# Block transposes on VectorE for gathered expert rows, with empty places left out of the row transfers

## The chip, the cores and the metric

One core of one Trainium2 chip runs the whole program. The metric is the device time of one execution in microseconds (us). Lower is better.

## The reference, cut to what matters

Two transformer blocks follow each other; the change concerns the routed experts at the end of the second. Each of 512 tokens is sent to 4 of 32 experts, which makes 2048 rows, and each row goes through its expert's gate, up and down matrices (all 1024 x 1024, f32).

```python
def routed_experts(x, w_router, b_router, w_gate, b_gate, w_up, b_up, w_down, b_down):
    ...
    top_vals, top_idx = lax.top_k(logits, TOP_K)
    gates = jax.nn.softmax(top_vals, axis=-1).astype(x.dtype)
    ...
    def expert_block(args):
        xb, e = args
        gt = jnp.minimum(xb @ w_gate[e] + b_gate[e], SWIGLU_LIMIT)
        up = jnp.clip(xb @ w_up[e] + b_up[e], -SWIGLU_LIMIT, SWIGLU_LIMIT)
        hid = gt * jax.nn.sigmoid(SWIGLU_ALPHA * gt) * (up + 1.0)
        return hid @ w_down[e] + b_down[e]

    y_rows = lax.map(expert_block, (x_rows, block_e)).reshape(n_rows, D)
    out = jnp.zeros((T + 1, D), x.dtype).at[row_tok].add(y_rows * row_gate[:, None])[:T]
```

## The kernel before, in words

The program runs in stages, each a block in which the five engines have their own instruction streams and meet by semaphores. The first 1200 us are the first block, the second block's token mixer and the router. `stage_route` then computes on chip which token stands in which place of which slot, and `stage_experts` runs the experts.

A **slot** is 64 places (`CAP`) of one expert. An expert with more than 64 rows has two slots. With these inputs there are 45 slots, so 45 x 64 = 2880 places for 2048 rows; the other 832 places are empty. For an empty place the lists hold token 0 and gate 0. Slots run in the order of a table that mixes experts of two slots and of one, five experts to a round; later in this program a round is seven slots.

`stage_experts` is a loop over slots, written out by hand for each engine in `body(i, first)`. What it does for slot i:

- **Gather.** The normed tokens lie in DRAM as `h_halves`, two half rows of 512 per token. GpSimd (`gather`, L2556 to L2559) copies the slot's column of row numbers, adds a small `tick` that orders things, and issues one indirect DMA of 128 half rows of 2 KB into `slot_x`. There is one such buffer, so `gather(i+1)` waits for `x_turned` of slot i.
- **Turn.** TensorE turns `slot_x` in four 128 x 128 transposes into a PSUM bank (`turn_x`, through the helper `turn`, L2670). ScalarE copies the bank twice, to `slot_xT_gate` and to a tile for up (L2601, L2604).
- **Products.** TensorE (L2700) makes 16 matmuls for gate, 16 for up and 16 for down; the trace shows each as two records. They stand in this order in the body of slot i: first half of gate(i), `turn_up(i-1)`, `turn_x(i+1)`, second half of gate(i), down(i-1), `turn_gate(i)`, up(i). Down needs `hT`, the hidden rows, that VectorE makes in `hidden` (L2798, L2800, L2805) after `turn_up`.
- **Result and store.** VectorE multiplies down's bank by the gates (`result`, L2813, `y_ok`), then does `gate(i)` (L2789 to L2793). ScalarE's queue issues two plain stores of 64 half rows each into `expert_rows` in DRAM (`store`, L2625). `result` of the next slot waits for them (`y_out`).
- **Weights.** SyncE issues 1 MB loads, four for each matrix of each expert (`load`, L2432), as soon as the chunk that they overwrite is used. Gate has a spare place in the ring, from which ScalarE moves it (L2636). A chunk of any matrix is one contiguous megabyte: partition p of chunk c holds two rows of the matrix that lie together.

All weights are read once per expert: 12.58 MB. At the end GpSimd gathers every token's four rows from `expert_rows` (L2585), and they are summed. The last two slots are taken from SBUF. A choice whose row is not in `expert_rows` reads a row of zeros, so ScalarE's queue zeroes the rows from 2048 to 4096 during the first block's feed-forward, in 16 stores of 512 KB (L1453).

Of the kernel before, what the change touches and what calls it, by code (L numbers as in the profile page):

```python
# [15 lines left out]
P = 128  # L16
# [29 lines left out]

SLOT = 4096
# [1331 lines left out]
def stage_ffn(nc, A, G):  # L1379


    with ExitStack() as ctx:
# [52 lines left out]
        @block.sync  # L1435
        def _(sp):
            sp.wait_ge(out.y_done, T)
            ln.load(sp)
            G.W.upto(sp, G.W.index[("q2",)] + RING)
            sp.wait_ge(G.y_zeroed, 16 * (-(-(LIST - EXPERTS) * CAP // P)))  # L1440
# [276 lines left out]
def stage_second(nc, A, G):  # L1717
# [4 lines left out]
    with ExitStack() as ctx:  # L1722
# [37 lines left out]
        def _(sp):  # L1760
# [14 lines left out]
            for t in range(T):  # L1775
                sp.wait_ge(ln.ready, t + 1)
                sp.dma_start(G.h_dram[2 * t * P:2 * (t + 1) * P, :].rearrange("(p h) n -> p (h n)", h=2),
                             G.X[:, t, :]).then_inc(G.h_out, 16)
# [237 lines left out]
        def _(dve):  # L2016
# [5 lines left out]
            nc.vector.tensor_scalar(G.tok2[:], G.tok[:], 2.0, None, ALU.mult)  # L2022
# [3 lines left out]
            nc.vector.tensor_scalar(G.upper[:], G.tok[:, 0:1], float(CAP), None, ALU.is_ge)  # L2026
# [154 lines left out]
def stage_route(nc, A, G):  # L2181
# [14 lines left out]
    iota, rank, steps, tok, tok2, upper, place = G.iota, G.rank, G.steps, G.tok, G.tok2, G.upper, G.place  # L2196
# [17 lines left out]
    G.late_tiles += [slothot[:, 4 * n:4 * n + 4].rearrange("p a b s -> p (a b s)") for n in range(4)]  # L2214
    nrow = sb("slots_row", [P, E])
# [31 lines left out]
    def _(pool):  # L2247
        pool.wait_ge(G.h_out, 16 * T)
# [3 lines left out]
        nc.gpsimd.indirect_dma_start(X.xg[:], None, G.h_dram[:, :], bass.IndirectOffsetOnAxis(X.ids[:, 0:1], 0))\  # L2252
# [52 lines left out]
    def _(dve):  # L2305
        step = chain(dve, q["step"])
        nc.vector.memset(new[:, 0:1], 0.0)
        step(nc.vector.tensor_copy(idxf[:], idx[:, :, 0:TOP_K]))
# [84 lines left out]
        dve.wait_ge(q["list_done"], 1)  # L2393
        nc.vector.tensor_copy(G.slot_gates[:], ps[:, 3, LIST:2 * LIST])
        nc.vector.tensor_scalar(G.slot_place[:], ps[:, 3, 0:LIST], 0.5, None, ALU.mult).then_inc(place_list_ok, 1)
        nc.vector.tensor_scalar(G.slot_tokens[:], ps[:, 3, 0:LIST], upper[:, 0:1], None, ALU.add).then_inc(list_ok, 1)
# [8 lines left out]
class Experts:  # L2405
# [7 lines left out]
    def __init__(self, nc, ctx, A, G):  # L2413
# [7 lines left out]
        self.xg = ctx.enter_context(nc.sbuf_tensor("slot_x", [P, HALF], F32))  # L2421
# [34 lines left out]
def stage_experts(nc, A, G):  # L2456
# [319 lines left out]
    def _(dve):  # L2776
# [51 lines left out]
        for t in range(T):  # L2828
            add_bias(t)
# [188 lines left out]
```

## Time and profile before

| | us |
|---|---|
| three timed runs | 2310.27, 2312.61, 2317.48 |
| median | 2312.61 |
| profiled execution, its own time | 2317.26 |
| span of its instructions | 2315.4 |
| TensorE busy | 2236.8 (97% of the span) |
| VectorE, ScalarE, GpSimd busy | 874.5, 646.0, 335.8 |
| mean granted TensorE clock | 0.98 of full |
| moved by DMA | 569.42 MB, 246 GB/s over the span |

The profiled execution's time is its span and about 2 us around it; it lies 4.7 us above the median. The page divides the span in 40 slices of 57.9 us; the expert loop fills the last 19 of them. Busy shares are averages; what bounds a stretch is read from the chain of waits in that stretch. "issue" in brackets behind a row is time in which the engine waited for nothing that the profile shows.

### The profile page before, as it was taken

Reading aid. Unit: us, or ns where it says so; the run is one execution under the profiler, and the core shown is the slowest. Engines: PE = TensorE matmul, PEld = TensorE weight load, DVE = VectorE, ACT = ScalarE, POOL = GpSimd, SP = SyncE. Lnnn points to the kernel's source line nnn. Section 1 sums busy time; section 2 is a strip of 40 time slices with the busy share of each in tenths; the row PEclk is TensorE's granted clock in tenths of the full one; section 3 lists DMA queues with packets and bytes.
Section 4 is the critical chain, followed back from the end, with each engine's and each line's share of the span. In section 5 each row is a group of like instructions: output and inputs, shape, how many; then the busy total and the mean of one; then the engine's idle time right before and its main releaser. Section 6 shows DMA issues by size and latency. Waiting matters only on the chain. (4 is left out here: it accounts for less than half of the span.)

```text
span 2315.4 us, 27080 instructions
## 1 busy us (share of the span) xinstructions
PE 2236.8 (97%) x9635; PEld 1065.3 (46%) x9636; DVE 874.5 (38%) x1582; ACT 646.0 (28%) x850; POOL 335.8 (15%) x289
## 2 busy tenths in 40 slices
PE   6999999999999999899989999999999999999998
PEld 2445666545766747345545333333333333333332
DVE  1983666534625346524534111121111111111216
ACT  1212222311010000003202444353444444444430
POOL 4462115430000000001200101001010001010111
PEclk9999999999999999999986999999999999999999
DMA  8563322321612123230018969999999999999997
GB/s 330 205 203 84 92 83 73 137 74 71 254 73 73 73 87 113 73 131 1 0 38 336 419 273 390 423 423 409 422 423 410 422 407 424 422 411 423 422 415 293
DMA packets 139444, 569.42 MB, mean 246 GB/s; under 512 B 12311, under 2 KB 47308, under 8 KB 88172
## 3 DMA queue, kind: packets, MB, share of 16 engines
q1 hardware_dynamic: 123584, 527.89, 57.6%
q0 software_dynamic: 6272, 20.62, 2.3%
q10 hardware_dynamic: 9516, 19.99, 2.2%
q8 instruction: 41, 0.67, 0.1%
q14 instruction: 31, 0.25, 0.0%
HBM read 544.53 MB, written 23.92 MB: 246 GB/s over the span
## 5 line engine op out<-in xcount | busy, mean ns | idle before, releaser
L2700 PE MATMUL banks<-expert_ring,slot_token_gate 128*64 128x512 f32 x2880 | 638.4, 595 | 5.2 <-DMA expert_ring<-in_w_up_dram 3.0
L2700 PEld LDWEIGHTS banks<-expert_ring,slot_token_gate 128*64 128x64 f32 x2880 | 202.7, 137 | 401.3 <-issue 388.2
L2636 ACT COPY expert_ring<-expert_ring 128x2048 f32 x176 | 324.6, 1896 | 75.3 <-DMA expert_ring<-in_w_gate_dram 63.9
L2700 PE MATMUL banks<-expert_ring,slot_xT_gate 128*64 128x512 f32 x1440 | 329.8, 600 | 1.6 <-issue 0.9
L2700 PEld LDWEIGHTS banks<-expert_ring,slot_xT_gate 128*64 128x64 f32 x1440 | 100.5, 138 | 189.2 <-issue 182.1
L2813 DVE TENSOR_SCALAR col_onehot<-banks,slot_gates 128x512 f32<-128x512 f32 x45 | 33.8, 750 | 403.4 <-PE banks L2700 403.4
L2798 DVE TENSOR_TENSOR slot_token_gate<-banks,expert_bias_T 128x512 f32<-128x512 f32 x45 | 31.1, 692 | 297.3 <-PE banks L2670 296.4
L522 PE MATMUL banks<-hT,weight_ring 128*128 128x512 f32 x320 | 139.5, 594 | 4.0 <-DMA weight_ring<-in_w_in_dram 3.1
L2556 POOL COPY slot_ids<-slot_tokens 128x1 int32 (+1 forms) x45 | 8.2, 183 | 892.1 <-PE banks L2670 892.1
L1065 PE MATMUL banks<-hT,weight_ring 128*128 128x512 f32 x256 | 114.7, 598 | 0.0
L1518 PE MATMUL banks<-hT,weight_ring 128*128 128x256 f32 x512 | 112.9, 380 | 1.2 <-PE banks L1526 0.9
L2610 ACT COPY col_onehot<-banks 128x512 f32<-128x512 f32 x45 | 26.4, 586 | 307.9 <-PE banks L2700 307.9
L772 PE MATMUL banks<-weight_ring,mixT 128*128 128x512 f32 x256 | 112.2, 594 | 0.0
L1518 PEld LDWEIGHTS banks<-hT,weight_ring 128*128 128x128 f32 x512 | 96.9, 190 | 17.4 <-issue 4.4
L522 PEld LDWEIGHTS banks<-hT,weight_ring 128*128 128x128 f32 x320 | 60.1, 190 | 80.8 <-issue 77.5
L1518 PE MATMUL banks<-token_half_sums,weight_ring 128*128 128x256 f32 x384 | 84.3, 379 | 1.4 <-DVE hT L1359 1.4
L1526 PE MATMUL banks<-weight_ring,hidden_T 128*128 128x512 f32 x192 | 84.1, 593 | 0.9 <-PE banks L1518 0.9
L1518 PEld LDWEIGHTS banks<-token_half_sums,weight_ring 128*128 128x128 f32 x384 | 72.9, 190 | 11.7 <-issue 1.8
L772 PEld LDWEIGHTS banks<-weight_ring,mixT 128*128 128x128 f32 x256 | 47.8, 190 | 56.3 <-issue 56.3
L2616 ACT COPY col_onehot<-banks 128x512 f32<-128x512 f32 x45 | 26.3, 584 | 165.0 <-PE banks L2700 165.0
L2670 PEld LDWEIGHTS banks<-ident,col_onehot 128*128 128x128 f32 x360 | 37.7, 140 | 75.2 <-issue 66.5
L1065 PEld LDWEIGHTS banks<-hT,weight_ring 128*128 128x128 f32 x256 | 47.0, 190 | 52.2 <-issue 52.2
(454 smaller groups left out, 2573.1 us busy)
## 6 DMA issues: line engine op xcount, KB each, us to landing
expert_ring<-in_w_gate_dram SPq DMA_DIRECT2D x128, 1024.0 KB, 14.8
expert_ring<-in_w_up_dram SPq DMA_DIRECT2D x128, 1024.0 KB, 13.1
expert_ring<-in_w_down_dram SPq DMA_DIRECT2D x128, 1024.0 KB, 11.9
weight_ring<-in_w_ada_dram SPq DMA_DIRECT2D x12, 2048.0 KB, 11.5
weight_ring<-in_w_in_dram SPq DMA_DIRECT2D x8, 2048.0 KB, 11.7
weight_ring<-in_w_ff_in_dram SPq DMA_DIRECT2D x8, 2048.0 KB, 11.4
weight_ring<-in_w_ff_out_dram SPq DMA_DIRECT2D x8, 2048.0 KB, 10.8
weight_ring<-in_w_in_dram SPq DMA_DIRECT2D x24, 512.0 KB, 6.2
```

Of the source, the lines that this page charges most:

```text
L522: m = nc.tensor.matmul(ps[:, n % 4, :], w[:, k, b * P:(b + 1) * P], G.hT[:, k, :], start=(k == 0), stop=(k == KB - 1))
L772: m = self.nc.tensor.matmul(G.ps[:, bank, :], G.mixT[:, k0 + k, t * P:(t + 1) * P], G.W.view(("out", (k0 + k) // 4))[:, k % 4, h * HALF:(h ...
L1065: x = nc.tensor.matmul(out, w[:, k, :], G.hT[:, k, :], start=(k == 0), stop=(k == KB - 1))
L1518: m = nc.tensor.matmul(bank(f, name, j)[:, b, :], y[:, k, at:at + P], x[:, k, :], start=(k == 0), stop=(k == 3))
L1526: m = nc.tensor.matmul(bank(f, name, j), x[:, k, j * P:(j + 1) * P], y[:, k, :], start=(k == 0), stop=(k == 3))
L2610: nc.scalar.copy(side_by_side(gate_tok), paired(ps[:, B_G, :])).then_inc(q["g_copied"], 1)
L2616: nc.scalar.copy(side_by_side(up_tok), paired(ps[:, B_U, :])).then_inc(q["u_copied"], 1)
L2636: nc.scalar.copy(flat_ring[:, c * size:(c + 1) * size], flat_ring[:, bass.ds(source + c * size, size)])\
L2670: m = nc.tensor.transpose(ps[:, bank, j * P:(j + 1) * P], cols, G.ident[:])
L2700: x = nc.tensor.matmul(ps[h * CAP:(h + 1) * CAP, bank, :], lhs[:, k % 4, (k // 4) * CAP:(k // 4 + 1) * CAP], X.ring[:, m, k, h * HALF:(h + ...
L2798: nc.vector.tensor_tensor(up, turned_product(B_UT), cols, ALU.add).then_inc(q["u_biased"], 1)
L2813: nc.vector.tensor_scalar(to, ps[:, B_D, :], G.slot_gates[:, at], None, ALU.mult).then_inc(q["y_ok"], 1)
```

## The change

- **Turn.** `turn_x` leaves TensorE. VectorE does it in four block transposes of 64 partitions x 256 elements, from `slot_x` into `x_now` (a part of the SBUF tile `hT`), as the first thing in its body, ahead of `hidden(i-1)`. ScalarE's two copies read SBUF instead of PSUM.
- **Layout.** A 32 x 32 block transpose puts column 8p + k on partition p, block k. So the gate and up matrices are loaded with rows 8p + k on partition p: two rows together (8 KB) from every 32 KB. Down is loaded as before. The half rows in `h_halves` hold other columns, and their four stores become eight with runs of 1 KB.
- **Empty places, gather.** An empty place's number lies beyond a bound, and the gather carries `bounds_check`, so that such a row is left out. `slot_x` is cleared once at the start.
- **Empty places, store.** The store moves from ScalarE's queue to GpSimd: the slot's column of row numbers (`out_rows`) is copied, a tick added, and an indirect DMA writes `y` as half rows, with numbers beyond the bound left out. In GpSimd's body it stands behind `gather(i+1)` and waits for `y_ok` of slot i-1.
- **Zeros.** Since empty rows are no longer written, all 4096 rows are zeroed, in 4 stores of 4 MB.
- **Lists.** VectorE makes the new lists: about a dozen small instructions at the head of `stage_route`, and five more once the list of places is there.

```diff
-            for r in range(EXPERTS * CAP, LIST * CAP, P):
-                n = min(P, LIST * CAP - r)
-                act.dma_start(G.y_dram[r:r + n, :], zeros[0:n, :]).then_inc(G.y_zeroed, 16)
+            for r in range(0, LIST * CAP, 8 * P):
+                act.dma_start(G.y_dram[r:r + 8 * P, :].rearrange("(p a) n -> p a n", a=8),
+                              zeros[:].unsqueeze(1).to_broadcast([P, 8, D])).then_inc(G.y_zeroed, 16)
...
         dve.wait_ge(q["list_done"], 1)
+        step(nc.vector.tensor_scalar(skipped[:], ps[:, 3, 0:LIST], 0.0, X.skip[:, 0:1], ALU.is_equal, ALU.mult))
+        nc.vector.tensor_tensor(X.out_rows[:], skipped[:], base[:], ALU.add)
         nc.vector.tensor_copy(G.slot_gates[:], ps[:, 3, LIST:2 * LIST])
...
-        nc.vector.tensor_scalar(G.slot_tokens[:], ps[:, 3, 0:LIST], upper[:, 0:1], None, ALU.add).then_inc(list_ok, 1)
+        for quarter in range(4):
+            token_half, row_half = quarter // 2, quarter % 2
+            x = nc.vector.tensor_scalar(G.slot_tokens[32 * quarter:32 * quarter + 32, :],
+                                        ps[32 * token_half:32 * token_half + 32, 3, 0:LIST], NO_ROW + row_half,
+                                        X.limit[32 * token_half:32 * token_half + 32, 0:1], ALU.add, ALU.min)
+        x.then_inc(list_ok, 1)
...
-        src = w[bass.ds(e, 1), k0 * P:(k0 + nk) * P, :].rearrange("a (p k) n -> p (a k) n", p=P)
+        if m < 2:
+            src = w[bass.ds(e, 1), :, :].rearrange("a (p k) n -> p (a k) n", k=KB)[:, k0:k0 + nk, :]
+        else:
+            src = w[bass.ds(e, 1), k0 * P:(k0 + nk) * P, :].rearrange("a (p k) n -> p (a k) n", p=P)
...
-            nc.gpsimd.indirect_dma_start(xg[:], None, G.h_dram[:, :], bass.IndirectOffsetOnAxis(ids[:, 0:1], 0))\
+            nc.gpsimd.indirect_dma_start(xg[:], None, G.h_dram[:, :], bass.IndirectOffsetOnAxis(ids[:, 0:1], 0),
+                                         bounds_check=2 * S - 1, oob_is_err=False)\
                 .then_inc(G.xg_in, 16)
 
         def body(i, first):
             pool.wait_ge(q["x_turned"], i + 1)
             gather(i + 1)
+            store(i - 1)
...
+        def store(i):
+
+            at = slice(i, i + 1) if isinstance(i, int) else bass.ds(i, 1)
+            pool.wait_ge(q["y_ok"], i + 1)
+            nc.gpsimd.tensor_copy(X.out_ids[:], X.out_rows[:, at]).then_inc(out_ids_ok, 1)
+            pool.wait_ge(out_ids_ok, i + 1)
+            if not (isinstance(i, int) and i == 0):
+                pool.wait_ge(held_out, i)
+            nc.gpsimd.tensor_tensor(tick[:, 4:5], tick[:, 0:1], tick[:, 0:1], ALU.add).then_inc(held_out, 1)
+            nc.gpsimd.indirect_dma_start(y_halves, bass.IndirectOffsetOnAxis(X.out_ids[:, 0:1], 0), y, None,
+                                         bounds_check=2 * LIST * CAP - 1, oob_is_err=False).then_inc(G.y_out, 16)
...
             if not zero:
                 turn_up(i - 1)
-            turn_x(i + 1)
...
+        def turn_x(i):
+            dve.wait_ge(G.xg_in, i * 16 + 16)
+            if not (isinstance(i, int) and i == 0):
+                dve.wait_ge(q["xu_ok"], i)
+            for token_half in range(2):
+                rows = slice(CAP * token_half, CAP * token_half + CAP)
+                cols = slice(CAP // 2 * token_half, CAP // 2 * token_half + CAP // 2)
+                for n in range(2):
+                    x = nc.vector.transpose(x_now[CAP * n:CAP * n + CAP, :, cols],
+                                            xg[rows, 256 * n:256 * n + 256].rearrange("p (c k) -> p k c", k=KB))
+            x.then_inc(q["x_turned"], 1)
...
         def body(i, first):
+            turn_x(i + 1)
             hidden(i - 1)
             result(i - 1, first)
             dve.wait_ge(q["hT_ok"], i)
             gate(i)
```

The order of instructions on GpSimd in the loop over slots, before (names: `slot_ids` is the column of row numbers, `slot_x` the gathered rows, `h_halves` the tokens in DRAM):

```order
L2507 ISA
L2556 ISA
L2556 COPY slot_ids<-slot_tokens 128x1
L2557 REGISTER_ALU
L2551 TENSOR_TENSOR tick<-tick 1x1
L2559 DMA slot_x<-h_halves,slot_ids 128x512
L2507 ISA
L2507 COMPARE_AND_BRANCH
```

and of the change (`expert_rows` are the stored rows, `col_onehot` the tile that holds `y`):

```order
L2595 COPY slot_ids<-slot_tokens 128x1
L2596 REGISTER_ALU
L2590 TENSOR_TENSOR tick<-tick 1x1
L2598 DMA slot_x<-h_halves,slot_ids 128x512
L2615 ISA
L2615 COPY slot_out_ids<-slot_out_rows 128x1
L2619 TENSOR_TENSOR tick<-tick 1x1
L2620 DMA expert_rows<-col_onehot,slot_out_ids 8192x512
L2546 REGISTER_ALU
L2546 COMPARE_AND_BRANCH
```

The store of slot i-1 now stands between one gather and the next on this engine.

The head of VectorE's body of a slot in the loop, up to the product's result, in the change (`hT` in the first row is the tile that holds `x_now`; L2845 to L2852 are `hidden`, L2860 is `result`):

```order
L2826 STREAM_TRANSPOSE hT<-slot_x 64x8x32 x4
L2815 ISA
L2815 TENSOR_LOAD slot_bias_at
L2815 ISA x2
L2845 ISA
L2845 TENSOR_TENSOR slot_token_gate<-banks,expert_bias_T 128x512
L2847 TENSOR_SCALAR slot_token_gate<-slot_token_gate 128x512
L2852 SCALAR_TENSOR_TENSOR slot_token_gate<-slot_token_gate,col_onehot 128x512
L2858 REGISTER_ALU
L2860 REGISTER_ALU
L2860 TENSOR_SCALAR col_onehot<-banks,slot_gates 128x512
```

The four transposes are new; what stands behind them is in its old order.

## Rows read from the trace of the kernel before

**Rows 1.** The page, the chain that ended last, its shares by line.
```profile
PE banks L2700 36%; DMA expert_ring<-in_w_up_dram 5%; PE banks L2670 3%; PE banks L2756 1%; DMA slot_x<-h_halves,slot_ids 0%; PE banks L2437 0%; PE banks L2747 0%; PE banks L2299 0%; DVE X L2849 0%; DVE X L2872 0%; ACT L2260 0%; ACT gate_exp L2260 0%; DVE X L2861 0%; DVE X L2867 0%; POOL slot_x L2252 0%
```

**Rows 2.** Stretches: length, busy by engine (instructions), PE clock, DMA share, GB/s.
```profile
1300.00:1350.00 50.00, 50.00 (x240) 17.82 (x242) 10.19 (x17) 21.22 (x20) 6.06 (x9) 1.00 0.72 291
...
1500.00:1550.00 50.00, 50.00 (x244) 18.37 (x242) 9.48 (x16) 21.00 (x20) 4.24 (x8) 1.00 1.01 422
```

**Rows 3.** The chain in order of time: start, length, what.
```profile
1367.62 10.45 PE banks L2700 x48
1378.65 10.45 PE banks L2700 x48
1390.17 10.45 PE banks L2700 x48
...
1476.06 21.49 DMA expert_ring<-in_w_up_dram
...
2113.57 21.23 DMA expert_ring<-in_w_up_dram
```

**Rows 4.** The DMA view from 1450 to 2250 us.
```profile
DMA packets 51917, 334.63 MB, mean 418 GB/s; under 512 B 6512, under 2 KB 6512, under 8 KB 13339
```

**Rows 5.** Timeline of one slot: start, length, engine, line, idle before, releaser.
```profile
1616.07 0.66 PE L2670 MATMUL banks<-ident,col_onehot 128*128 128x128 f32 x4
1616.57 0.64 PE L2670 MATMUL banks<-ident,slot_x 128*128 128x128 f32 x4
1616.88 0.69 DVE L2798 TENSOR_TENSOR slot_token_gate<-banks,expert_bias_T 128x512 f32<-128x512 f32 x1 [8.05 <-PE banks L2670]
1617.37 0.18 POOL L2556 COPY slot_ids<-slot_tokens 128x1 int32 x1 [20.30 <-PE banks L2670]
1618.07 0.69 DVE L2805 SCALAR_TENSOR_TENSOR slot_token_gate<-slot_token_gate,col_onehot 128x512 f32<-128x512 f32 x1
1618.23 1.40 POOL L2559 DMA_INDIRECT slot_x<-h_halves,slot_ids  x1 [0.15 <-issue]
1620.19 0.14 PEld L2700 LDWEIGHTS banks<-expert_ring,slot_token_gate 128*64 128x64 f32 x2 [0.29 <-issue]
1627.90 0.75 DVE L2813 TENSOR_SCALAR col_onehot<-banks,slot_gates 128x512 f32<-128x512 f32 x1 [9.14 <-PE banks L2700]
1628.84 0.69 DVE L2789 TENSOR_TENSOR col_onehot<-banks,expert_bias_T 128x512 f32<-128x512 f32 x1 [0.18 <-issue]
```

**Rows 6.** The tile `slot_x` from 1450 to 2250 us: its gathers.
```profile
L2559 POOL DMA_INDIRECT slot_x<-h_halves,slot_ids x35: 1266/1397/1398, 1458.8 to 2232.9; - x35
...
DMA to landing us min/median/max: 7.0/7.3/7.5
```

**Rows 7.** GpSimd's timeline where VectorE is idle.
```profile
1261.78 0.99 POOL L2559 DMA_INDIRECT slot_x<-h_halves,slot_ids  x1 [0.29 <-issue]
...
2252.94 0.94 POOL L2585 DMA_INDIRECT expert_ring<-expert_rows,choice_row  x1 [0.30 <-issue]
```

**Rows 8.** VectorE's timeline: two instructions of 256 elements.
```profile
1230.71 0.62 DVE L2376 TENSOR_SCALAR slot_token_gate<-slot_token_gate,route_tok 128x256 f32<-128x256 f32 x2
```

**Rows 9.** The DMA view from 516 to 521 us, `w_ff_in` alone.
```profile
DMA packets 974, 1.96 MB, mean 392 GB/s; under 512 B 16, under 2 KB 16, under 8 KB 974
```

**Rows 10.** Timeline at the head of the expert stage.
```profile
1217.78 0.18 DVE L2316 RECIPROCAL gate_sum<-gate_sum 128x4 f32<-128x4 f32 x1 [1.40 <-ACT gate_exp L2260]
...
1250.34 1.13 PE L2670 MATMUL banks<-ident,slot_x 128*128 128x128 f32 x4
...
1252.15 6.58 PE L2700 MATMUL banks<-expert_ring,slot_xT_gate 128*64 128x512 f32 x16 [0.68 <-ACT slot_xT_gate L2601]
...
1260.23 0.74 PE L2670 MATMUL banks<-ident,slot_x 128*128 128x128 f32 x4 [1.50 <-DMA slot_x<-h_halves,slot_ids]
```

**Rows 11.** ScalarE's timeline: the zeroing stores and the copies behind them.
```profile
580.74 11.51 ACTq L1453 DMA_DIRECT2D expert_rows<-zeros  x13
592.29 1.07 ACT L1457 COPY hidden_T<-banks 128x512 f32<-128x512 f32 x2 [11.45 <-issue]
```

More of the change, by code:

```diff
@@ L45 @@
 MOST = S // CAP
+NO_ROW = 4096.0
 SLOT = 4096
@@ L1776, in _ @@
                 sp.wait_ge(ln.ready, t + 1)
-                sp.dma_start(G.h_dram[2 * t * P:2 * (t + 1) * P, :].rearrange("(p h) n -> p (h n)", h=2),
-                             G.X[:, t, :]).then_inc(G.h_out, 16)
+                for half in range(2):
+                    sp.dma_start(G.h_dram[2 * t * P:2 * (t + 1) * P, :].rearrange("(p a) (n j) -> p a n j", a=2, n=2)[:, half],
+                                 G.X[:, t, :].rearrange("p (n a j) -> p a n j", a=2, n=2)[:, half]).then_inc(G.h_out, 16)
         @block.gpsimd
@@ L2570, in _ @@
         gather(1)
-        last = loop(pool, body)
+        last = loop(pool, body, ending)
         before = pool.value_load(G.last_slot[0:1, 1:2], min_val=EXPERTS - 2, max_val=MAX_SLOTS - 2)
@@ L2620, in sigmoid @@
             nc.scalar.activation(sg, gt, ACT.Sigmoid, scale=1.702).then_inc(q["sg_ok"], 1)
-        def store(i):
-            act.wait_ge(q["y_ok"], i + 1)
-            for h in range(2):
-                act.dma_start(G.y_dram[bass.ds(i * CAP, CAP), h * HALF:(h + 1) * HALF],
-                              y[h * CAP:(h + 1) * CAP, :]).then_inc(G.y_out, 16)
         def move_gate(i):
@@ L2642, in body @@
             move_gate(i + 1)
-            if not (isinstance(i, int) and i == 0):
-                store(i - 1)
             sigmoid(i)
@@ L2668, in turn @@
             for j in range(4):
-                cols = paired_rows(src, j) if src is xg else src[:, j * P:(j + 1) * P]
-                m = nc.tensor.transpose(ps[:, bank, j * P:(j + 1) * P], cols, G.ident[:])
+                m = nc.tensor.transpose(ps[:, bank, j * P:(j + 1) * P], src[:, j * P:(j + 1) * P], G.ident[:])
             m.then_inc(q[done], 1)
-        def turn_x(i, prologue=False):
-            pe.wait_ge(G.xg_in, i * 16 + 16)
-            if not prologue:
-                pe.wait_ge(q["xu_ok"], i)
-            turn(xg, B_X, "x_turned")
         def turn_gate(i):
@@ L2689, in turn_up, with product @@
             turn(up_tok, B_UT, "u_turned")
-        def product(lhs, bank, m, parts, landed, slot=None):
+        def product(rows, bank, m, parts, landed, slot=None):
             for c in parts:
@@ L2711, in down @@
                 pe.wait_ge(q["y_ok"], i)
-            product(hT, B_D, 2, range(PARTS), landed)
+            product(lambda k: hT[:, k % 4, (k // 4) * CAP:(k // 4 + 1) * CAP], B_D, 2, range(PARTS), landed)
         def body(i, first):
@@ L2720, in body @@
                 pe.wait_ge(q["g_copied"], i)
-            product(xTg, B_G, 0, range(PARTS // 2), now, None if zero else i)
+            product(lambda k: xTg[:, k, :], B_G, 0, range(PARTS // 2), now, None if zero else i)
             if not zero:
                 turn_up(i - 1)
-            turn_x(i + 1)
-            product(xTg, B_G, 0, range(PARTS // 2, PARTS), now, None if zero else i)
+            product(lambda k: xTg[:, k, :], B_G, 0, range(PARTS // 2, PARTS), now, None if zero else i)
             if not zero:
@@ L2731, in body @@
                 pe.wait_ge(q["u_copied"], i)
-            product(xTu, B_U, 1, range(PARTS), now)
+            product(lambda k: xTu[:, k, :], B_U, 1, range(PARTS), now)
         X.turn_bias(pe, ps, 1).then_inc(q["bias_turned"], 1)
@@ L2737, in _ @@
         X.bias_product(ps, 3, 6).then_inc(G.bias_sum, 1)
-        turn_x(0, True)
         body(0, True)
@@ L2826, in body @@
             gate(i)
-        dve.wait_ge(G.h_out, 16 * T)
-        for t in range(T):
+        dve.wait_ge(G.h_out, 32 * T)
+        for t in range(T - 1):
             add_bias(t)
+        dve.wait_ge(q["bias_turned"], 1)
+        turn_x(0)
+        add_bias(T - 1)
         nc.vector.tensor_scalar(away[:], G.iota[:, 0:T], -float(P), None, ALU.mult).then_inc(away_ok, 1)
         dve.wait_ge(q["bias_ok"], 1)
+        turn_x(1)
         gate(0)
```

70 lines of the change are left out of this document (48 added, 22 removed).

## The prediction

> **What bounds the kernel now.** I read four things in turn: the chain that ended last, the busy table by stretches, the chain in order of time in the expert loop, and one slot's timeline. The chain lies for its largest part on the expert products [rows 1], so the change acts where the time is made. The stretches show two limits side by side: TensorE is busy all the time, and from about 1450 us the DMA engines are full as well, at 422 GB/s, while at 1300 us they still had a quarter of slack [rows 2].
>
> The chain shows the pattern of a slot: pieces of 10.45 us of products, with starts 11.03 and 11.52 us apart, 22.55 us for a slot [rows 3]. The shorter gap has four transposes, the longer one eight, so turning `slot_x` costs TensorE 11.52 - 11.03 = 0.49 us. From 1476 us the chain also passes, once in a round of seven slots, through an up weight. From the first such piece to the fifth there are 637.5 us, 159.4 us a round [rows 3]. TensorE's own work is 7 x 22.55 = 157.85 us of it; the other 1.5 us it waits for weights. A round moves five experts, 62.9 MB, and 7 x 0.524 MB of half rows (a gather and a store of 128 x 2 KB each), 66.6 MB; at the mean of 418 GB/s [rows 4] that takes 159.4 us. So **both are full: TensorE by 157.85 us a round, DMA by about 159.**
>
> **The change part by part.**
>
> *Transposes off TensorE.* 45 x 0.49 = 22 us is all that TensorE can give; a slot is then 22.06 us, a round 154.4.
>
> *Half rows left out.* 832 of 2880 places are empty, 29%. That takes 7 x 0.524 x 0.29 = 1.06 MB off a round, 1.6%, or 2.5 us at 418 GB/s. So if the transfers shrink evenly, DMA asks for 156.9 us a round, and if the engine with the fullest rows sets the pace, up to 159.4. I take 157.9: 13 of the 45 slots are second slots that hold only an expert's overflow, and there most transfers lose rows.
>
> The Trainium skill ("DMA: Bandwidth & Descriptors", The descriptor swizzle) says that an engine serves fixed partitions. By it the upper end would hold, since the low places of a slot are never empty: 159.4 a round, and the sum below would be -2 instead of -9.5 us. No row here shows single engines.
>
> *The loop through GpSimd.* This is the new wait, and what I looked at longest. In GpSimd's body the store of slot i-1 stands between the gather of i+1 and that of i+2, and it waits for `y_ok`, which down(i-1) ends. VectorE has `turn_x` ahead of `hidden`, so a late gather holds back `hT` and with it the next down. From the first weight load of one down to that of the next:
>
> - down begins until VectorE starts the result, 1620.19 to 1627.90: 7.71; the result 0.75 [rows 5]
> - GpSimd wakes (0.16, from the last transpose at 1617.21 to 1617.37), copy and tick until the DMA starts 0.86 [rows 5]
> - making the store: 0.94 alone to 1.40 beside VectorE [rows 6, 7]. I take 1.2, since its start falls in `gate`
> - to the next copy 0.3 [rows 7], and copy and tick again 0.86
> - the gather to landing: 7.3 with 1.40 of making [rows 6]; it now stands where VectorE is idle, so 6.9
> - VectorE wakes 0.15; four transposes of 256 elements. An instruction of that size takes 0.31, one of 512 takes 0.69 [rows 5, 8]. I take 0.35 each, 1.4, since a transpose should run at an element a cycle as the latter does
> - a register load of which 0.2 shows (bounds 0 and 0.94, the time from the start of the result to that of `gate`, which has such a load between them [rows 5])
> - `hidden`, 1616.88 to 1618.76, is 1.88, and 0.15 until TensorE [rows 5]
>
> The sum is **22.5 us** for a slot. With the low ends it is 21.8, under TensorE's 22.06; with the high ends (1.40, 7.3, 4 x 0.69, 0.94) 25.2. The value lies within 0.1 us of the old slot. A round by this loop is 157.5. The nearly empty slots may land sooner; I count nothing for that.
>
> The Trainium skill ("SBUF — State Buffer", Who interferes with whom) says that GpSimd is shut out while VectorE runs in a two-port mode. The rows agree: making a gather takes 0.99 us with VectorE idle and 1.40 beside it [rows 6, 7]. This speaks against a second indirect DMA on that engine; by the mean of both the sum is as above.
>
> *A round then* is set by the largest of 154.4, 157.5 and 157.9, and some bunching of weights stays. I take 157.9 against 159.4: 1.5 us x 5 rounds = -7.5 us. The nine slots before 1476 us, where DMA has slack, go from 22.55 to 22.5: -0.5.
>
> *Weights of gate and up from scattered rows.* The runs stay 8 KB, 32 KB apart. I charge nothing. The nearest row is `w_ff_in`, runs of 2 KB that lie 16 KB apart: 392 GB/s [rows 9] against 422 [rows 2]. As a bound, 8% on two thirds of the loop's DMA time, some +50 us.
>
> *Head of the stage.* The new small instructions at the top fill the 1.40 us that VectorE waits there [rows 10] and run over by 0.4. Five more behind the list at about 0.2 each are +1.0. Against it the first `turn_x` and copy leave TensorE's path (1250.34 to 1252.15, 1.81) and so does the 1.50 us wait for the second gather [rows 10]; half of that wait comes back on VectorE. Sum about -1.5; bounds +1 and -3.
>
> *Zeros.* The four stores carry 16.8 MB, 40 us of transfer where DMA has little else. The risk is ScalarE: it was stuck in issuing for 11.51 us and copied the first feed-forward product only at 592.29 [rows 11]. I take nothing: thirteen stores, 6.8 MB, left in that time, faster than 418 GB/s could move them, so issuing is not tied to the transfer, and there are now four to issue. If it were, the copies would come near 620 us, and TensorE, which needs their bank for a later product, would stand for at most the 28 us between.
>
> *No cost.* ScalarE loses its two store issues and gains nothing; its copies have the same size. The eight stores of `h_halves` are hidden by the routing. The tail has one more indirect DMA ahead of the 16 last gathers; VectorE adds their first rows when it is free, so 0 to +1.
>
> **Sum:** -7.5 - 0.5 - 1.5 = -9.5 us. The profiled execution's 2317.3 would become 2307.8. It stands 4.7 above the median; taken from the median of 2312.6 the result is **2303 us**. Of this kernel about 0.3%, 7 us, can be told from no change.
>
> **The rivals.**
>
> *A. TensorE's whole saving arrives.* The loop comes out at its low end and half rows left out free all of their DMA time: a round at 156, five times -3.4, nine slots at -0.49, the head -1.5: -23, 2290 us. For it: the chain is TensorE's for most of its length. Against it: DMA is full.
>
> *B. The loop through GpSimd decides; slower.* Place: VectorE stands at `turn_x` for `slot_x`, behind it `hidden`, and TensorE stands ahead of down in every slot. Before, GpSimd sat idle for 20.30 us ahead of each gather and nobody was kept [rows 5]; now its two DMAs lie in a loop that is as long as the slot. It decides from a loop of 22.8 us a slot on, 0.3 above my sum. At 23.3 (transposes of 0.5, store and gather both of 1.4) it costs 36 x 0.5 + 9 x 0.75 = +25, with the head +23: 2336 us. At the high ends it would be beyond 2400. For it: a sum of ten terms with hardly any slack, and none of them can be done early. Against it: each is taken from a row, and the undisturbed 0.94 us for making is on its side.
>
> *C. Nothing to measure.* The DMA engines stay as full as before, because a left-out row still costs its share or the fullest engine sets the pace. The round stays at 159; only the head and the nine slots give 1 to 5 us: 2309 us. The change would here not do what it says about the transfers. The Trainium skill's rule on fixed partitions, above, is this case.
>
> *D. Weights load more slowly.* Full DMA engines pass on every per cent: at 395 instead of 422 GB/s on two thirds of the bytes, +45 us, 2358 us. For it: the same engines are full. Against it: the only scattered row of the trace [rows 9] has runs of 2 KB, which can explain its 392 alone.
>
> **How the numbers follow.** The forecast (2296 to 2305) has 0.33, A 0.15, C 0.23, B 0.25, D 0.04. Faster by over 0.3% is the forecast and A: 0.48. Same is C, with a little of B's near side: 0.24. Slower is the rest of B and D: 0.28. The range reaches from A's 2290 to 2332, which takes in B up to about 23.2 us a slot and leaves out its far side and D. For the forecast and A alone it would be 2290 to 2306.
>
> **What would show it.** Right: TensorE's pieces 11.03 us apart twice in a slot; `slot_x` landing about 19 us after the first load of down; STREAM_TRANSPOSE at 0.3 to 0.4 us; a round near 158 us; DMA still full from about 1450 us. The GB/s then stay at 418 to 423 and the bytes fall by some 6.8 MB in the loop, less the 8.4 MB more of zeros. Wrong: VectorE idle before the transposes until `slot_x` lands, and TensorE idle before down, released by `hT` (B); a round of 159 with both idle times short (C); longer landings of gate and up than of down (D); ScalarE's copies behind the zeros after 606 us, with a hole in TensorE.

## The result and the profile after

The changed kernel is slower: 2348.03 us, median of 4 runs (2346.49 to 2348.79), against 2314.67 us of the kernel before (2310.27 to 2317.48). The ratio is 1.0139, with a 95% interval of 1.0124 to 1.0154. The forecast of 2303 was on the wrong side, and the time lies beyond the range too. The profiled execution took 2348.71 us, with a span of 2346.9, 31.5 more than the span before.

The page after: the chain that ended last, by engine and by line, and three of its groups.

```profile
PE 16%; DMA 14%; DVE 8%; issue 6%; POOL 2%; DVEq 1%; POOLq 1%; ACT 0%; ACTq 0%
...
L2739 PE MATMUL banks<-expert_ring,slot_token_gate 128*64 128x512 f32 x2880 | 637.8, 595 | 38.9 <-DVE slot_token_gate L2852 38.9
...
L2826 DVE STREAM_TRANSPOSE hT<-slot_x 64x256 f32<-64x256 f32 x184 | 117.5, 638 | 303.6 <-DMA slot_x<-h_halves,slot_ids 291.6
...
expert_rows<-zeros ACTq DMA_DIRECT2D x4, 4096.0 KB, 29.4
```

Before, the expert products alone made 36% of the chain [rows 1]. Now TensorE has 16% in all, beside the gathers of `slot_x` and VectorE. VectorE stands 291.6 us for gathers, and TensorE 38.9 us for `hT` (L2852), a wait that was not there before, when this group (the down and up products) stood idle for 5.2 us in all:

```profile
L2700 PE MATMUL banks<-expert_ring,slot_token_gate 128*64 128x512 f32 x2880 | 638.4, 595 | 5.2 <-DMA expert_ring<-in_w_up_dram 3.0
```

The stretches of the change, with the columns of [rows 2]:

```profile
1300.00:1350.00 50.00, 49.14 (x232) 16.52 (x230) 15.30 (x25) 26.20 (x22) 6.32 (x14) 1.00 0.93 388
1500.00:1550.00 50.00, 47.73 (x224) 15.84 (x222) 15.55 (x25) 23.09 (x21) 5.95 (x12) 1.00 1.01 422
```

TensorE was busy for all 50 us of both stretches before; now 0.9 and 2.3 us of them are idle. One slot in the timeline, from one result of down to the next (only the pieces on the path, as in [rows 5]):

```profile
1671.88 0.75 DVE L2860 TENSOR_SCALAR col_onehot<-banks,slot_gates 128x512 f32<-128x512 f32 x1 [7.39 <-PE banks L2739]
...
1672.82 0.18 POOL L2615 COPY slot_out_ids<-slot_out_rows 128x1 int32 x1 [19.28 <-DVE col_onehot L2860]
...
1673.80 1.02 POOL L2620 DMA_INDIRECT expert_rows<-col_onehot,slot_out_ids  x1 [0.54 <-issue]
...
1674.84 0.50 POOL L2595 COPY slot_ids<-slot_tokens 128x1 int32 x1
...
1676.11 1.06 POOL L2598 DMA_INDIRECT slot_x<-h_halves,slot_ids  x1 [0.51 <-issue]
...
1683.10 2.60 DVE L2826 STREAM_TRANSPOSE hT<-slot_x 64x256 f32<-64x256 f32 x4 [7.80 <-DMA slot_x<-h_halves,slot_ids]
...
1685.73 0.69 DVE L2845 TENSOR_TENSOR slot_token_gate<-banks,expert_bias_T 128x512 f32<-128x512 f32 x1
...
1687.66 7.09 PE L2739 MATMUL banks<-expert_ring,slot_token_gate 128*64 128x512 f32 x32 [0.81 <-DVE slot_token_gate L2852]
...
1694.99 0.75 DVE L2860 TENSOR_SCALAR col_onehot<-banks,slot_gates 128x512 f32<-128x512 f32 x1 [7.39 <-PE banks L2739]
```

From one result to the next this is the loop of rival B: result, store, gather, turn, `hidden`, down, and the slot is as long as it, 1694.99 - 1671.88 = 23.11 us. The second loss lies in ScalarE's queue at the zeros, against [rows 11], and in TensorE behind it:

```profile
581.72 0.60 ACTq L1453 DMA_DIRECT2D expert_rows<-zeros  x1
582.35 0.69 ACTq L1453 DMA_DIRECT2D expert_rows<-zeros  x1
583.07 21.97 ACTq L1453 DMA_DIRECT2D expert_rows<-zeros  x2
605.08 1.07 ACT L1458 COPY hidden_T<-banks 128x512 f32<-128x512 f32 x2 [21.87 <-issue]
...
610.57 16.88 PE L1519 MATMUL banks<-token_half_sums,weight_ring 128*128 128x256 f32 x64 [8.25 <-DVE weight_ring L1375]
```

TensorE waits there for VectorE (L1375), and VectorE for ScalarE's copy. The hole of 8.25 us is not the whole loss. The 64 products behind it take 16.88 us where the same ones took 13.98 before, because the clock is low after the hole (columns of [rows 2]):

```profile
610.57:614.00 3.43, 3.43 (x8) 2.80 (x9) 2.27 (x1) 0.00 (x0) 0.00 (x0) 0.50 1.02 420
614.00:620.00 6.00, 6.00 (x24) 5.03 (x24) 0.69 (x1) 0.00 (x0) 0.00 (x0) 0.81 1.03 422
```

The granted clock is 0.50, the lower level of 1.2 GHz, for the first 3.4 us and 0.81 in the mean of the next 6; before, it was 1.00 over these products. 8.25 + 2.90 is 11.15 of the 11.3 us in the table's second row.

**Where the 31.5 us are**, by the starts of the same instructions in both traces:

| stretch | before | after | more |
|---|---|---|---|
| start to the first feed-forward product | 569.54 | 571.92 | 2.4 |
| that product to the first down product of the feed-forward part | 51.43 | 62.74 | 11.3 |
| to the first result of the expert loop | 666.94 | 668.10 | 1.2 |
| loop: first to last result, 44 slots | 998.91 | 1015.62 | 16.7 |
| last result to the end of the span | 28.6 | 28.5 | -0.1 |

So there are two losses, 16.7 us in the loop and 11.3 us at the zeros, and the experiments take them in turn. The first row and the third are no more than scatter. The time to the first feed-forward product lies between 569.2 and 572.5 in the kernels below, which don't differ ahead of it. The third row lies between 661.2 and 669.5 us in the four kernels that route like the one before.

### The profile page after: what moved, and what is told of

The parts are those of the page before. It is cut to its first block and busy times, and to the rows that moved or that the text cites. A ratio compares the mean times of both kernels' runs of the same rounds, so it can differ in the third digit from the quotient of the medians.

```text
span 2346.9 us, 26999 instructions
## 1 busy us (share of the span) xinstructions
PE 2225.7 (95%) x9451; PEld 1041.3 (44%) x9452; DVE 992.0 (42%) x1782; ACT 648.7 (28%) x850; POOL 381.0 (16%) x418
## 3 DMA queue, kind: packets, MB, share of 16 engines
q0 software_dynamic: 9712, 24.99, 2.7%
## 5 line engine op out<-in xcount | busy, mean ns | idle before, releaser
L2739 PE MATMUL banks<-expert_ring,slot_token_gate 128*64 128x512 f32 x2880 | 637.8, 595 | 38.9 <-DVE slot_token_gate L2852 38.9
L2826 DVE STREAM_TRANSPOSE hT<-slot_x 64x256 f32<-64x256 f32 x184 | 117.5, 638 | 303.6 <-DMA slot_x<-h_halves,slot_ids 291.6
L2860 DVE TENSOR_SCALAR col_onehot<-banks,slot_gates 128x512 f32<-128x512 f32 x45 | 33.8, 751 | 326.2 <-PE banks L2739 326.1
L2615 POOL COPY slot_out_ids<-slot_out_rows 128x1 int32 (+1 forms) x43 | 7.6, 177 | 816.2 <-DVE col_onehot L2860 816.2
## 6 DMA issues: line engine op xcount, KB each, us to landing
weight_ring<-in_w_in_dram SPq DMA_DIRECT2D x8, 2048.0 KB, 11.5
weight_ring<-in_w_ff_in_dram SPq DMA_DIRECT2D x8, 2048.0 KB, 11.3
```

Of the source, the lines that this page charges most:

```text
L2739: x = nc.tensor.matmul(ps[h * CAP:(h + 1) * CAP, bank, :], rows(k), X.ring[:, m, k, h * HALF:(h + 1) * HALF], start=(k == 0), stop=(k == K ...
L2826: x = nc.vector.transpose(x_now[CAP * n:CAP * n + CAP, :, cols], xg[rows, 256 * n:256 * n + 256].rearrange("p (c k) -> p k c", k=KB))
L2860: nc.vector.tensor_scalar(to, ps[:, B_D, :], G.slot_gates[:, at], None, ALU.mult).then_inc(q["y_ok"], 1)
```

## The experiments

Two theories stood for the loop. L: the loop through GpSimd costs, because each gather waits behind the store of a result. V: the transposes on VectorE cost in themselves, wherever they stand. For the zeros, Z: ScalarE held in issuing opened TensorE's hole. Except for "gather first" by itself, every kernel that differs from the change in the loop has the zeros repaired as in the first one. Here is what all of them gave; "loop" is from the first to the last result in the profiled execution, "zero stage" is the table's second row. The experiments ran in three jobs on three chips, each with its own runs of the kernel before, so medians are to be compared through the ratios.

| kernel | us, median | ratio to before, 95% interval | loop | zero stage |
|---|---|---|---|---|
| the kernel before | 2314.7 to 2317.9, by job | 1 | 998.9 | 51.4 |
| the change | 2348.0 | 1.0139 [1.0124, 1.0154] | 1015.6 | 62.7 |
| zeros from SyncE | 2330.7 | 1.0073 [1.0056, 1.0089] | 1013.6 | 51.4 |
| gather first | 2317.5 | 1.0011 [1.0001, 1.0021] | 984.3 | 63.1 |
| both | 2303.2 | 0.9936 [0.9918, 0.9954] | 984.6 | 51.4 |
| before, four zero stores | 2331.9 | 1.0073 [1.0059, 1.0088] | 997.3 | 62.6 |
| before, 32 zero stores | 2340.1 | 1.0099 [1.0081, 1.0118] | 998.5 | 73.0 |
| turn after hidden | 2302.0 | 0.9948 [0.9930, 0.9966] | 986.8 | 51.4 |
| neighbouring columns | 2301.9 | 0.9944 [0.9925, 0.9964] | 987.9 | 51.4 |
| before, scattered weights | 2312.0 | 0.9995 [0.9981, 1.0010] | 998.7 | 51.4 |
| stores from ScalarE | 2309.8 | 0.9980 [0.9968, 0.9991] | 991.5 | 51.4 |
| both, no place left out | 2310.3 | 0.9971 [0.9959, 0.9983] | 993.3 | 51.4 |
| turned twice | 2526.5 | 1.0902 [1.0866, 1.0937] | 1207.3 | 51.4 |
| gather first, turned twice | 2348.4 | 1.0123 [1.0104, 1.0142] | 1026.8 | 51.4 |

"Turned twice" has two runs, the others four to twelve. In "neighbouring columns" and "before, scattered weights" the columns of `slot_x` meet the wrong rows of the weights, so their output is not the reference's; instructions and bytes of a slot are the same.

**Zeros from SyncE.**

```diff
 # sync, behind ln.load(sp); the same lines are gone from scalar
+            sp.wait_ge(zeros_ok, 1)
+            for r in range(0, LIST * CAP, 8 * P):
+                sp.dma_start(G.y_dram[r:r + 8 * P, :].rearrange("(p a) n -> p a n", a=8),
+                              zeros[:].unsqueeze(1).to_broadcast([P, 8, D])).then_inc(G.y_zeroed, 16)
```

> The changed kernel with its four zero stores moved from ScalarE's queue to SyncE's, which has nothing to issue from about 573 to 620 us; nothing else differs. Theory Z (ScalarE's 22 us in issuing is what opened TensorE's 8.25 us hole): ScalarE's first copy comes back to about 583 us, the hole in TensorE goes, and the time falls by about 11 us, to 2337. Rival Z2 (the 16.8 MB of zeros themselves delay the feed-forward weights that follow): no more than 3 us come back, and the hole moves to a wait for a weight. The expert loop stays at 23.1 us a slot by either.

SyncE's and ScalarE's rows in that trace:

```profile
571.26 31.75 SPq L1442 DMA_DIRECT2D expert_rows<-zeros  x4
620.59 1.91 SPq L142 DMA_DIRECT2D weight_ring<-in_w_ff_in_dram  x2
...
580.51 1.08 ACT L1458 COPY hidden_T<-banks 128x512 f32<-128x512 f32 x2
```

Z holds, and Z2 falls. SyncE is now held for 31.75 us, but its next load is due only at 620.59. ScalarE's copy starts at 580.51, and the stage takes 51.42 us, exactly what it took before the change. By the ratios the time fell by some 15 us, more than 11, and the rest is not accounted for. The profiled run can't settle it, since it is the fastest of six (2324.8 to 2336.6). In it, the stretch from the first down product of the feed-forward part to the first result took 660.2 us, 7.9 less than in the change, and its routing part ran at a higher granted clock:

```profile
1100.00:1150.00 50.00, 44.79 (x161) 24.21 (x161) 26.02 (x52) 14.28 (x33) 12.81 (x4) 0.97 0.00 0
```

The kernel before, which reaches this stretch within 0.4 us of the same time, has 0.89 there, and the change 0.86. That part varies by 8 us between kernels with the same routing, as said above, so I compare stages, and ratios of medians only for what is larger.

**The kernel before with other zero stores.** One has the change's four stores of 4 MB, the other keeps stores of 0.5 MB but covers the whole table:

```diff
-            for r in range(EXPERTS * CAP, LIST * CAP, P):
+            for r in range(0, LIST * CAP, P):
```

> The kernel before with the changed kernel's zeroing alone: four stores of 4 MB that cover the whole table, from ScalarE, in place of sixteen of up to 0.5 MB over its upper part. Theory Z: it is slower than the kernel before by about 11 us (2326), with ScalarE standing some 22 us in issuing. If the 11 us came from something else in the change, it is within 2 us of the kernel before.

> The kernel before, with its zero stores of 0.5 MB over the whole table: thirty-two in place of sixteen, 16.8 MB, as much as the change's four. Theory Z3 (issuing is held back by how much is still outstanding on the queue, whatever the number of DMAs): ScalarE stands for 22 to 30 us, as with four stores of 4 MB, and the time is 2326 to 2340. Rival Z4 (what holds it back is the size of a single store): the time stays within 5 us of the kernel before.

ScalarE's queue in the two kernels, four stores first:

```profile
582.13 22.61 ACTq L1452 DMA_DIRECT2D expert_rows<-zeros  x2
604.78 1.07 ACT L1457 COPY hidden_T<-banks 128x512 f32<-128x512 f32 x2 [22.58 <-issue]
```

```profile
580.52 32.40 ACTq L1453 DMA_DIRECT2D expert_rows<-zeros  x29
612.97 1.07 ACT L1457 COPY hidden_T<-banks 128x512 f32<-128x512 f32 x2 [32.35 <-issue]
```

The change's zeroing alone costs the kernel before 11.1 us in the stage. Z3 holds in sign and Z4 falls: it isn't the size of one store. But the count matters in the other direction than I had taken it: the same 16.8 MB hold ScalarE for 32.4 us as 29 of 32 small stores and for 22.6 us as the last two of four large ones. With the small stores TensorE's hole is 18.72 us. SyncE was held for 31.75 us by the same four large stores that hold ScalarE for 23.3 (581.72 to 605.04). What may be outstanding when the engine is let go is therefore not one number of bytes, and what it is stays open.

**Gather first, alone and with the zeros repaired.**

```diff
         def body(i, first):
-            pool.wait_ge(q["x_turned"], i + 1)
-            gather(i + 1)
+            pool.wait_ge(q["x_turned"], i + 2)
+            gather(i + 2)
             store(i - 1)
```

`gather(2)` is made ahead of the loop, and `ending` does nothing.

> The changed kernel with GpSimd's order shifted: in its body for slot i it makes the gather of slot i+2 first, then the store of slot i-1, so no gather waits for a result any more. Theory L (the loop result, store, gather, turn, hidden, down is what makes a slot 23.1 us): slot_x lands long before it is wanted, VectorE's 291 us of waits for it go, TensorE's own work (22.06 us a slot, 154.4 a round) and DMA (about 158 a round) are left, so the loop of 44 intervals falls from 1015 to between 975 and 995 us: 2308 to 2328 us in all. Rival V (the four transposes of 0.64 us on VectorE, 2.6 us a slot ahead of hidden, cost it however early slot_x is there): hidden stays late, a slot stays above 22.8 us, and the time stays within 5 us of 2348. Rival M (DMA is the bound): slots of about 22.7 us, 2335 us.

> Both edits together: zero stores from SyncE, and GpSimd's gather ahead of the store. If theories Z and L hold, their savings add, since they lie in different stages: 2297 to 2317 us, which is at or below the kernel before. If L's rivals hold, about 2325 to 2337.

The page with both edits, the chain and two groups, and one stretch:

```profile
PE 37%; DMA 6%; DVE 1%; issue 1%; ACT 1%; SPq 0%; POOL 0%; DVEq 0%; ACTq 0%; POOLq 0%
...
L2740 PE MATMUL banks<-expert_ring,slot_token_gate 128*64 128x512 f32 x2880 | 635.8, 594 | 6.2 <-DVE slot_token_gate L2853 6.2
...
L2827 DVE STREAM_TRANSPOSE hT<-slot_x 64x256 f32<-64x256 f32 x184 | 117.7, 640 | 180.2 <-ACT slot_token_gate L2659 173.2
```

```profile
1500.00:1550.00 50.00, 50.00 (x238) 17.30 (x238) 16.31 (x26) 21.57 (x20) 7.70 (x15) 1.00 1.01 422
```

L holds, and V and M fall. The transposes still take 0.64 us, VectorE no longer waits for `slot_x`, and TensorE is full again. Slots are 22.07 us apart, except that once in seven one takes 23.8 to 25.8 for a gate weight. The four rounds that end with such a slot are 157.1, 158.3, 157.4 and 157.4 us, and the last seven slots, without one, 153.9. This version beats both kernels, by 0.6% against the one before.

**The loop cut at other places.** In VectorE's body:

```diff
-            turn_x(i + 1)
             hidden(i - 1)
+            turn_x(i + 1)
             result(i - 1, first)
```

> Zero stores from SyncE, and VectorE's body turns slot_x(i+1) after hidden(i-1) instead of before it; GpSimd keeps the change's order, store ahead of the next gather. Theory L (it is the loop result, store, gather, turn, hidden, down that costs, and it can be cut at any of its places): late as slot_x is, it no longer holds hidden, a slot falls from 23.1 to about 22.1 us, and the time to that of the kernel with gather and store exchanged, 2300 to 2310 us. Rival G (two indirect DMAs in a slot are too much for GpSimd whatever waits for them, and only the early gather helped): slot_x now lands too late for the turn ahead of result, 2320 to 2335 us.

And with GpSimd's store gone, ScalarE's two plain stores of the kernel before in its place, which wait for `y_ok` behind `move_gate` and count 32 on `y_out`:

```diff
 # gpsimd, body
             gather(i + 1)
-            store(i - 1)
 # scalar, body
             move_gate(i + 1)
+            if not (isinstance(i, int) and i == 0):
+                store(i - 1)
```

> Zero stores from SyncE, and the stores of results are ScalarE's two plain ones of the kernel before again, with the empty places in them; gathers leave empty places out as in the change. Theory L: the gather no longer stands behind a result, so the loop is gone: a slot 22.07 us, and a round longer than with both made by GpSimd by the empty places that are stored again, 7 x 0.262 MB x 0.29 = 0.53 MB or 1.3 us at 418 GB/s: 2303 + 6 = 2309 us, between 2300 and 2315. Rival V (the transposes on VectorE are what costs): 2325 to 2335 us.

Both have slots of 22.07 us again, 986.8 and 991.5 us for the loop. G falls by the first of them, which keeps both indirect DMAs in GpSimd's old order: they are not too much for it, as long as nobody waits for their sum. V falls by the second once more. Storing the empty places again lengthened the loop by 6.9 us against the version with both repairs, where 5 x 1.3 were expected.

**Neighbouring columns.**

```diff
-                    xg[rows, 256 * n:256 * n + 256].rearrange("p (c k) -> p k c", k=KB))
+                    xg[rows, 256 * n:256 * n + 256].rearrange("p (k c) -> p k c", c=CAP // 2))
```

> Zero stores from SyncE, and the four transposes of a slot read 256 neighbouring columns of slot_x as they lie, instead of every eighth one; the output is then not the reference's, since the columns meet the wrong rows of the weights. The order of the loop is the change's. Theory S (the stride of 32 bytes is what makes a transpose cost 0.64 us where I had put 0.35): they fall to 0.3 to 0.4 us, the loop by 1.1 us, to TensorE's 22.07 a slot, 2300 to 2310 us in all. Rival T (an f32 transpose costs this in any layout): 0.64 us and 2325 to 2335 us, as with the zero stores moved alone.

```profile
L2826 DVE STREAM_TRANSPOSE hT<-slot_x x184: 436/440/444, 1253.7 to 2243.3; 64x256 f32<-64x256 f32 x184
...
  DMA slot_x<-h_halves,slot_ids: 262.3, 38
```

The tile's answer shows 0.44 us instead of 0.64, so the layout explains 0.2 of the 0.29 us by which I had undervalued a transpose; even without it, one costs more than 0.35. So S holds for two thirds of the error, and T falls. Four times 0.2 shortens the loop to 22.3 us, most slots fall to 22.1 to 22.7, and from the tenth slot on the kernel takes what the version with both repairs takes (630.5 against 630.2 us for 28 slots). VectorE still stands 262.3 us for gathers; it no longer costs. With this one term smaller, the change's own order, its zeros repaired, is 0.6% faster than the kernel before. Every eighth f32 is one read in 32 bytes. The Trainium skill ("SBUF — State Buffer", Door 1: The DMA port swizzle) says that memory lines have 16 bytes and that a read pays unless at least two fall into a line. By that rule the strided form must be the slower one, and the trace agrees.

**Turned twice.** Each slot's transposes are done a second time behind the first, in both orders.

```diff
-            for token_half in range(2):
+            for token_half in (0, 1, 0, 1):
+                if x is not None and token_half == 0:
+                    x.then_inc(turned_once, 1)
+                    dve.wait_ge(turned_once, i + 1)
```

> The change with its zero stores on SyncE, and each slot's four transposes done twice, the second pass behind the first; results are the same. The loop's order is the change's, store ahead of gather. Theory L: VectorE's turn lies in the loop, so a slot grows by the whole second pass, 4 x 0.64 + 0.1 = 2.7 us, from 23.1 to about 25.8: 2331 + 44 x 2.7 = 2449 us. If the turn were beside the path, a few us.

> The same doubled transposes in the order with the gather ahead of the store. Theory L: slot_x is there early, VectorE has some 11 us a slot to spare, and the second pass costs little: 2303 to 2310 us. If VectorE's turn costs wherever it stands ahead of hidden, a slot grows by up to 2.7 us: up to 2420.

In the change's order the loop grew by 193.8 us, 4.4 a slot instead of 2.7. TensorE's group of down and up on the page, its timeline and two stretches of it (columns of [rows 2]) give the rest:

```profile
L2740 PE MATMUL banks<-expert_ring,slot_token_gate 128*64 128x512 f32 x2880 | 712.0, 652 | 160.9 <-DVE slot_token_gate L2857 160.9
```

```profile
1724.38 8.60 PE L2740 MATMUL banks<-expert_ring,slot_token_gate 128*64 128x512 f32 x32 [3.46 <-DVE slot_token_gate L2857]
```

```profile
1724.40:1727.80 3.40, 3.40 (x10) 1.11 (x12) 0.00 (x0) 3.40 (x3) 0.00 (x0) 0.55 0.89 371
1727.90:1732.00 4.10, 4.10 (x22) 1.31 (x20) 0.00 (x0) 3.25 (x2) 0.00 (x0) 1.00 0.81 264
```

TensorE now idles 3.46 us ahead of down. After that the granted clock is 0.55, near the lower level of 1.2 GHz, for the next 3.4 us, and down takes 8.60 us instead of 7.09. Down lies in the loop, so in this slot that makes 2.7 + 1.5 = 4.2. Over the whole loop the group's idle time grew from 37.4 us (with the zeros alone repaired) to 160.9 and its busy time from 637.8 to 712.0, which is 2.8 + 1.7 us a slot against 4.4 measured. So my 2.7 was right for the transposes, and what I left out is the clock. In the change itself the idle time is 0.81 us and the clock stays at 1.00.

In the other order I expected at most 7 us and got 42.2 in the loop, with slots of 23.14, 1.07 longer. The timeline shows why:

```profile
1719.59 0.62 ACT L2660 COPY slot_token_gate<-hT 128x512 f32<-128x512 f32 x1
1720.32 3.93 DVE L2832 STREAM_TRANSPOSE hT<-slot_x 64x256 f32<-64x256 f32 x6 [5.21 <-ACT slot_token_gate L2660]
```

The turned block has one buffer, and its second reader is ScalarE's copy for up (L2660), which stands behind the end of the up product. From there to down there is room for one pass of 2.6 us and `hidden`, not for two. So the repaired order holds about 1.6 us of slack, not 11: 22.07 + 2.7 - 23.14. V, which fell for one pass, is right for two: once that slack is used up, transposes ahead of `hidden` cost wherever the gather stands. TensorE idles 0.85 us ahead of down here, and its clock stays at 1.00. With the turn behind `hidden` that limit should not stand ahead of `hidden`; no run doubled the transposes there.

**Scattered weights in the kernel before.** Only the gate and up loads are the change's.

```diff
+            if m < 2:
+                src = w[bass.ds(e, 1), :, :].rearrange("a (p k) n -> p (a k) n", k=KB)[:, k0:k0 + nk, :]
```

> The kernel before with one part of the change alone: the gate and up weights are read in rows 32 KB apart, as the change does, while slot_x keeps its order, so the output is not the reference's. My rival D (scattered rows load more slowly): up to +45 us. Theory N (they load at the same rate; the rounds of the later kernels at 416 GB/s speak for it): within 4 us of the kernel before.

The loop took 998.7 us against 998.9. Gate's and up's parts land after 14.6 and 13.2 us, as they do in the kernel before with the zeros alone changed (14.6 and 13.2). Runs of 8 KB that lie 32 KB apart cost nothing here: D falls.

**No place left out.**

```diff
-        nc.vector.memset(X.skip[:], 4.0 * NO_ROW)
+        nc.vector.memset(X.skip[:], 0.0)
-        step(nc.vector.memset(X.limit[:], 2.0 * NO_ROW))
+        step(nc.vector.memset(X.limit[:], 2.0 * S - 1.0))
```

> The kernel with both repairs (zero stores from SyncE, gather ahead of the store), and no place left out: the empty places get the row number of a real row in the gathers and their own row in the stores, so all 128 half rows move each time, as in the kernel before. Everything else stays. Theory E (the DMA engines set the round once the loop is cut, and a left-out row frees its share evenly): 1.06 MB more in a round, 2.5 us x 5 rounds, 12 us in all: 2303 + 12 = 2315. Rival F (the fullest of the engines set the pace, the low places are never empty, so leaving rows out frees nothing: case C of the prediction): within 3 us of 2303.

GpSimd's queue on the two pages, with both repairs and then with no place left out:

```profile
q0 software_dynamic: 9712, 24.99, 2.8%
```

```profile
q0 software_dynamic: 9712, 31.89, 3.5%
```

Without places left out the bytes are 6.9 MB more, the loop is 8.7 us longer and, by the ratios, the whole some 8 us. That lies between E (12) and F (3). In the full part DMA moves 419 GB/s without leaving rows out and 417 with it, so by this one pair of traces a left-out row frees some two thirds of its even share (8.7 of 12.5 us). The share is rough: the version with ScalarE's stores moved 3.3 MB more than the one with both repairs and its loop was 6.9 us longer. The packets stay at 9712: it is the bytes that go. A gather lands after 7.1 us in the median with either.

## Why the prediction was wrong

**What bounds the kernel: right.** With the loop cut, TensorE is full at 22.07 us a slot (22.06 forecast) and a round takes 157.1 to 158.3 us (157.9). That the version with both repairs measured 2303.2, the forecast's number, is luck: the kernel before stood at 2317.1 in that job, so the gain is 13.9 us where the forecast had 9.5. In the traces the loop gained 14.3 us against a forecast of 8: 2.8 in the first nine slots (0.5 counted), 7.1 in the next 28 (6), and 4.4 in the last seven (1.5), which had no wait for a weight.

**The loop through GpSimd: the step that failed.** The mechanism and its place were as rival B has them, and its formula gives 15.8 us for a loop of 23.1 where 16.7 were measured. The forecast's sum was too small. Term by term, from the slot shown above:

| term | forecast | measured |
|---|---|---|
| down until the result starts | 7.71 | 7.33 |
| result and wake of GpSimd | 0.91 | 0.94 |
| copy and tick, until the store | 0.86 | 0.98 |
| making the store | 1.20 | 1.02 |
| to the next copy | 0.30 | 0.02 |
| copy and tick, until the gather | 0.86 | 1.27 |
| gather, until the turn starts | 7.05 | 6.99 |
| **four transposes** | **1.40** | **2.60** |
| register load | 0.20 | 0.03 |
| `hidden` and wake of TensorE | 2.03 | 1.93 |
| sum | 22.52 | 23.11 |

Nine terms together came out 0.6 us under the forecast, and one 1.2 over it. I took 0.35 us for a transpose from a TENSOR_SCALAR that reads neighbouring elements [rows 8]; it took 0.64. The upper bound in the prediction, 0.69, had it. At 23.11 us the loop decides; the mean of the 44 slots is 23.08. That this term alone decided the sign for the loop is shown by "neighbouring columns": with 0.44 in its place the loop took 987.9 us instead of 1013.6, and 998.9 before.

**Zeros: the second step that failed,** charged at nothing. I saw that thirteen stores left faster than their bytes could move and concluded that issuing isn't tied to the transfer. The row shows only that some may be outstanding. The prediction named the case with a bound of 28 us and a sign to look for, copies behind 606 us with a hole in TensorE. The copy came at 605.08, 0.9 us short of that sign, the hole was 8.25 us, and with the low clock behind it the stage lost 11.3. It belonged in the range: by rival B's formula a loop of 23.1 us costs 36 x 0.3 + 9 x 0.55 = 15.8, less 1.5 for the head, and with 11.3 for this stage 2338 us comes out. Of the 10 us that this lacks, 2.1 are the kernel before, whose median became 2314.7, 2.3 the head and 0.9 the loop. The first row of the stretches, which is scatter, has 2.4 more; the last 2 are not accounted for.

**Half rows left out: right.** I charged 1.5 us a round, between nothing and the even share of 2.5, and 8.7 us over five rounds are 1.7. I had drawn the lower end, nothing freed, from the rule of fixed partitions in the Trainium skill ("DMA: Bandwidth & Descriptors", The descriptor swizzle). That end did not come true; no view shows single engines, so whether the rule doesn't hold for these transfers or the fullest engine doesn't set the pace stays open.

**GpSimd beside VectorE: put too high.** Making the store took 1.02 us (1.2 forecast). It does start in `gate`, but VectorE was busy for only 0.33 of these 1.02 us. The gather took 1.06 at 1676.11, with VectorE idle. With the gather beside `hidden`, in the repaired order, making it took 1.28 at 1680.93, nearer to the 1.40 of [rows 6].

**Head and tail.** The head, from the load of `b_down` rows to the first result, took 74.4 us against 73.6: +0.8 where I had -1.5, within the bounds of -3 and +1. The tail is equal, as said. **D** was rightly charged at nothing.

## What to carry to other kernels

When a change puts two steps of one engine's queue behind each other, walk the loop that it closes, and price each term by a row with the same access pattern; with no slack left, the term with the weakest row can decide the sign. Then look for the cut that costs nothing: here one exchange in GpSimd's order turned a loss of 0.7% into a gain of 0.6%. A queue that once held its engine while issuing may well do so for longer with more bytes, as here (11.5 us, then 22 to 32); give bulk stores to the engine whose next work is due last.

## What the runs showed of the hardware

- A VectorE transpose of 64 x 256 f32 takes 0.64 us when it reads every eighth element and 0.44 us when it reads neighbours.
- 16.8 MB of stores hold ScalarE, which issues them, for some 23 us as four DMAs (581.72 to 605.04) and for 34 us as thirty-two (579.12 to 612.92), and SyncE for 31.75 us as four.
- After 3.46 us of idle time TensorE worked at a granted clock of 0.55 for some 3.4 us, and after 8.25 us at 0.50 for 3.4 us and 0.81 for the next 6; after 0.81 us it kept 1.00.
- An indirect DMA with rows out of bounds keeps its number of packets (9712) and moves fewer bytes (24.99 MB instead of 31.89); its gather lands after the same 7.1 us.
- Loads of 8 KB runs 32 KB apart run as fast as contiguous ones with full DMA engines (the loop 998.7 against 998.9 us).
